# Keys and queries projected for two heads per matmul, the odd head staged through SBUF

**Profiler page.** How to read it: one execution, slowest core, us unless ns; L and a number is a source line. 1 busy time by engine, 2 the same in 40 slices (tenths; PEclk the granted TensorE clock), 3 DMA queues, 4 the chain that set the end, 5 groups by cost and what they waited for, 6 DMA issues and landing times.

```text
span 1691.5 us, 22455 instructions; the slowest of 8 cores (1668.0 to 1691.5 us)
## 1 busy us (share of the span) xinstructions
PE 1484.2 (88%) x7296; PEld 664.8 (39%) x7296; DVE 651.4 (39%) x922; ACT 622.0 (37%) x808; POOL 222.9 (13%) x224
## 2 busy tenths in 40 slices
PE   0488789999999999989849999778799999999983
PEld 0244434444444444434323444323344444444431
DVE  0456223433433343333572222125533333333455
ACT  1444046666666666578301111112211111111122
POOL 1000000000000000000012323200232333333320
PEclk8789999999999999999989999988999999999996
DMA  8332200000000000040042234093302331133014
GB/s 173 107 125 76 25 4 7 8 10 7 7 10 7 7 10 7 7 60 10 1 38 38 24 34 38 10 162 99 60 12 39 51 51 23 29 50 51 1 50 149
DMA packets 68881, 71.01 MB, mean 42 GB/s; under 512 B 29696, under 2 KB 45824, under 8 KB 68768
## 3 DMA queue, kind: packets, MB, share of 16 engines
q0 software_dynamic: 46528, 30.79, 15.1%
q1 hardware_dynamic: 22240, 38.78, 7.9%
HBM read 91.89 MB, written 8.45 MB: 59 GB/s over the span
## 4 chain that ended last, share of the span: by engine, by line
PE 78%; DVE 9%; DMA 7%; issue 3%; ACT 2%; DVEq 0%; POOL 0%; ACTq 0%; POOLq 0%; SPq 0%
PE pss L278 78%; DMA wsTb<-wsT 2%; DMA xres<-xown 2%; DVE h2T L753 1%; DVE ysb L296 1%; DVE vln L639 1%; DMA Wo<-w_o 1%; DVE hown L371 1%; DMA xbuf<-xprev 1%; ACT sq L742 1%; DMA xbuf<-xown 1%; DVE stmp L290 1%; DVE uT L290 1%; DVE vtmp L636 1%; DVE x1T L290 1%
## 5 line engine op out<-in xcount | busy, mean ns | idle before, releaser
L283 ACT ACTIVATE PT<-pss 128x1024 bf16<-128x1024 f32 (+2 forms) x480 | 382.8, 881 | 229.4 <-PE pss L278 226.6
L278 PE MATMUL pss<-hown,W 128*128 128x512 bf16 (+1 forms) x1152 | 269.2, 382 | 8.0 <-DVE KpT L296 5.0
L290 DVE TENSOR_TENSOR x1T<-pss,x1T 128x512 f32<-128x512 f32 x256 | 175.5, 691 | 243.6 <-PE pss L278 214.9
L278 PE MATMUL pss<-PT,VP 128*65 128x512 bf16 (+1 forms) x832 | 248.5, 369 | 17.0 <-DVE ysb L296 14.9
L278 PE MATMUL pss<-QpT,KpT 71*128 71x512 bf16 (+1 forms) x832 | 246.8, 370 | 1.0 <-DVE QpT L296 1.0
L278 PE MATMUL pss<-aT,W 128*128 128x512 bf16 x1024 | 229.4, 382 | 12.4 <-DVE x1T L290 12.4
L278 PE MATMUL pss<-h2T,W 128*128 128x512 bf16 x1024 | 229.3, 382 | 6.9 <-DVE x1T L290 6.9
L283 ACT ACTIVATE rl<-pss 128x512 f32<-128x512 f32 x128 | 75.6, 597 | 326.5 <-PE pss L278 326.5
L290 POOL TENSOR_TENSOR aT<-rl 128x512 bf16<-128x512 f32 x128 | 134.2, 1051 | 278.1 <-ACT rl L283 252.8
L278 PEld LDWEIGHTS pss<-hown,W 128*128 128x128 bf16 (+1 forms) x1152 | 113.1, 103 | 144.6 <-issue 31.1
L278 PEld LDWEIGHTS pss<-aT,W 128*128 128x128 bf16 x1024 | 100.5, 98 | 136.1 <-issue 17.4
(11 more groups left out here) (93 smaller groups left out, 995.3 us busy)
## 6 DMA issues: line engine op xcount, KB each, us to landing
xbuf<-xprev SPq DMA_DIRECT2D x4, 2048.0 KB, 12.2
xbuf<-xown SPq DMA_DIRECT2D x4, 2048.0 KB, 10.2
xres<-xown SPq DMA_DIRECT2D x32, 256.0 KB, 3.8
W<-w_up POOLq DMA_DIRECT2D x8, 1024.0 KB, 14.8
W<-w_down POOLq DMA_DIRECT2D x8, 1024.0 KB, 14.7
W<-w_in POOLq DMA_DIRECT2D x5, 1024.0 KB, 18.4
rec<-scr SPq DMA_DIRECT2D x32, 128.0 KB, 2.8
W<-w_in POOLq DMA_DIRECT2D x16, 256.0 KB, 7.4
```

Source lines behind the costliest of these rows:

```text
L278: S.op("pe", lambda e, a=(out, lhsT, rhs, start, stop): e.matmul(a[0], a[1], a[2], start=a[3], stop=a[4]), reads=r, writes=w)
L283: S.op("act", lambda e, a=(out, in_, func, scale): e.activation(out=a[0], in_=a[1], func=a[2], scale=a[3]), reads=r, writes=w)
L290: S.op(eng, lambda e, a=(out, in0, in1, op): e.tensor_tensor(a[0], a[1], a[2], a[3]), reads=r, writes=w)
```

**Starting point.**

| what | value |
|---|---|
| time, median of 3 runs | 1685.28 us (1678.7 to 1685.95) |
| the profiled execution's own time | 1693.07 us |
| its span on the slowest core | 1691.5 us |
| TensorE busy | 1484.2 us (88%) |
| VectorE busy | 651.4 us (39%) |
| ScalarE busy | 622.0 us (37%) |
| exponentials of the attention, 480 on ScalarE | 382.8 us |
| reciprocals of the attention, 32 on VectorE | 107.0 us, 3344 ns each |
| first score matmul, last copy of a query projection, last score matmul | 222.6, 729.9 and 790.9 us |
| the matmuls of the first norm end, the next matmul begins | 23.2 and 51.4 us |

**Computes.**

```python
h = rmsnorm(x, norm1_g)
p = h @ w_in                       # q | k | v | forget logits | u | v of the gate | gates
logf = log_sigmoid(f_logit + b_f)
c = cumsum(logf, axis=1)
logits = einsum('bqhd,bkhd->bhqk', q, k) * 64 ** -0.5
logits = logits + c[t] - c[s]      # per head, query t, key s
p = softmax(where(s <= t, logits, -inf))
y_a = einsum('bhqk,bkhd->bqhd', p, v) @ w_a
...                                # gate branch, merge, w_o, residual, MLP, final norm
```

**Patch.** The keys and queries of two heads (an even one and the next) come from one matmul with 128 weight columns instead of two with 64. The even head's half is copied from PSUM rows 0 to 63 as before; the odd head's half, on rows 64 to 127, is copied into a staging buffer in the unused upper half of `yaT`. The seven extra rows of the even head become a unit of their own with a copy of their own. For the odd head GpSimd copies the staged half into place later; its extra rows are made by a matmul over a window of 64 columns of `AK` or `AQ`, landing on rows 57 to 63, the other rows of the query side are zeroed, and its scores contract over all 128 rows. Heads 0 and 1 are both projected before the attention; an even head then has 24 units, issued during the odd head before it, and an odd head 12, issued during the even head before it, spread evenly. Apart from this, a memset of half of `wsTb` on VectorE, which needs that tile's load, moves from before stage A to after it.

```diff
-        S.op("dve", lambda e: e.memset(wsTb[64:128, :].rearrange("p (g i) -> p g i", i=128)[:, :, 0:64], 0.0),
-             reads=[B("wsTb")], writes=[B("wsTb")])
         S.op("dve", lambda e: e.memset(AK[:], 1.0), writes=[B("AK")])
         S.op("dve", lambda e: e.memset(AQ[:], 8.0), writes=[B("AQ")])
...
         stageA2b(7)
+        S.op("dve", lambda e: e.memset(wsTb[64:128, :].rearrange("p (g i) -> p g i", i=128)[:, :, 0:64], 0.0),
+             reads=[B("wsTb")], writes=[B("wsTb")])
...
-            def proj_units(h):
...
-                        for kc in range(8):
-                            mm(pss[0:64, 7 * 512:8 * 512], W[1][:, kc * 512 + h * 64:kc * 512 + h * 64 + 64],
-                               hsrc[:, kc * T + t0:kc * T + t0 + 512], kc == 0, kc == 7, [B("W1"), hB], [PB[7]])
-                        for b4 in range(4):
-                            mm(pss[64:71, 7 * 512 + b4 * 128:7 * 512 + (b4 + 1) * 128], AK4[:, ci * 4 + b4, h, :], identb[:], True, True,
-                               [B("AK"), B("identb")], [PB[7]])
-                        cp("dve", KpT[kb][0:71, ci * 512:(ci + 1) * 512], pss[0:71, 7 * 512:8 * 512], [PB[7]], [B("KpT%d" % kb)])
...
+            stg = yaT
+            def awin(A, blk, h):
+                off = 64 + (blk * 8 + h) * 7
+                return A[:, off - 57:off + 7]
+            def head_units(h):
...
+                            def u_main(kind=kind, ci=ci):
...
+                                for kc in range(8):
+                                    mm(pss[:, 7 * 512:8 * 512], wt[:, kc * 512 + p * 128:kc * 512 + (p + 1) * 128],
+                                       hsrc[:, kc * T + t0:kc * T + t0 + 512], kc == 0, kc == 7, [wB, hB], [PB[7]])
+                                cp("dve", dstA[0:64, c0:c0 + 512], pss[0:64, 7 * 512:8 * 512], [PB[7]], [dB])
+                                cp("dve", stg[64:128, sc0 + c0:sc0 + c0 + 512], pss[64:128, 7 * 512:8 * 512], [PB[7]], [sB])
+                            def u_aug(kind=kind, ci=ci):
...
+                                for b4 in range(4):
+                                    mm(pss[64:71, 7 * 512 + b4 * 128:7 * 512 + (b4 + 1) * 128], A4[:, ci * 4 + b4, hA, :], identb[:], True, True,
+                                       [AB, B("identb")], [PB[7]])
+                                cp("dve", dstA[64:71, c0:c0 + 512], pss[64:71, 7 * 512:8 * 512], [PB[7]], [dB])
...
+                            def u_b(kind=kind, ci=ci):
...
+                                cp("pool", dst[64:128, c0:c0 + 512], stg[64:128, sc0 + c0:sc0 + c0 + 512], [sB], [dB])
+                                for b4 in range(4):
+                                    mm(pss[0:64, 7 * 512 + b4 * 128:7 * 512 + (b4 + 1) * 128], awin(A, ci * 4 + b4, hB_), identb[:], True, True,
+                                       [AB, B("identb")], [PB[7]])
+                                cp("dve", dst[0:64, c0:c0 + 512], pss[0:64, 7 * 512:8 * 512], [PB[7]], [dB])
+                                if kind == "Q":
+                                    S.op("dve", lambda e, a=dst[0:57, c0:c0 + 512]: e.memset(a, 0.0), reads=[dB], writes=[dB])
...
-            for u in proj_units(0):
-                u()
+            for h0 in (0, 1):
+                for u in head_units(h0):
+                    u()
...
-            units = {h: proj_units(h) for h in range(1, NH)}
+            units = {h: head_units(h) for h in range(2, NH)}
...
-                    mm(o, Kt[0:71, j * 128:(j + 1) * 128], Qt[0:71, I * 512 + c0:(I + 1) * 512], True, not diag,
+                    r0, r1 = (0, 71) if kb == 0 else (0, 128)
+                    mm(o, Kt[r0:r1, j * 128:(j + 1) * 128], Qt[r0:r1, I * 512 + c0:(I + 1) * 512], True, not diag,
...
-                if h + 1 < NH and (k % per_head) % every == every - 1 and upos[h + 1] < len(units[h + 1]):
-                    units[h + 1][upos[h + 1]]()
-                    upos[h + 1] += 1
+                if h + 1 in units and upos[h + 1] < len(units[h + 1]):
+                    nu = len(units[h + 1])
+                    want = min(nu, ((k % per_head) + 1) * nu // max(1, per_head - 6) )
+                    while upos[h + 1] < want:
+                        units[h + 1][upos[h + 1]]()
+                        upos[h + 1] += 1
```

More of the change, by code:

```diff
@@ L209, in build @@
         wf = palloc("wf", [128, 64], BF16)
-        AK = palloc("AK", [128, 32 * 56], BF16)
-        AQ = palloc("AQ", [128, 16 * 56], BF16)
+        AK = palloc("AK", [128, 64 + 32 * 56], BF16)
+        AQ = palloc("AQ", [128, 64 + 16 * 56], BF16)
         acc = palloc("acc", [128, 8], F32)
@@ L214, in build @@
         kmask = palloc("kmask", [128, 32], F32)
-        mv16 = palloc("mv16", [128, 32], F32)
-        rs16 = palloc("rs16", [128, 16], F32)
-        st6 = palloc("st6", [128, 8], F32)
         rstd = at("rstd", [128, 512], F32, OFF_T)
@@ L232, in build @@
         tv16 = at("tv16", [128, 16], F32, sm + 832)
+        mv16 = at("mv16", [128, 32], F32, sm + 1280)
+        rs16 = at("rs16", [128, 16], F32, sm + 1408)
+        st6 = at("st6", [128, 8], F32, sm + 1472)
         W = [at("W%d" % i, [128, 4096], BF16, OFF_W + 8 * KB * i) for i in range(2)]
@@ L339, in build @@
         S.op("dve", lambda e: e.memset(acc[:], 0.0), writes=[B("acc")])
-        AK4 = AK[:, :].rearrange("p (b h c) -> p b h c", h=8, c=7)
-        AQ4 = AQ[:, :].rearrange("p (b h c) -> p b h c", h=8, c=7)
+        AK4 = AK[:, 64:].rearrange("p (b h c) -> p b h c", h=8, c=7)
+        AQ4 = AQ[:, 64:].rearrange("p (b h c) -> p b h c", h=8, c=7)
         for h in range(8):
@@ L467, in build @@
         dump("hown", hown[:, 0:512], [B("hown0")])
-        dump("AK", AK[:, :], [B("AK")])
-        dump("AQ", AQ[:, :], [B("AQ")])
+        dump("AK", AK[:, 64:], [B("AK")])
+        dump("AQ", AQ[:, 64:], [B("AQ")])
         dump("VP", VP[:, 16 * 520:17 * 520], [B("VP")])
@@ L473, in build @@
             S.reuse(B("yaT"), [B("xbuf0"), B("xbuf1")])
+            S.reuse(B("stgK"), [B("xbuf0"), B("xbuf1")])
+            S.reuse(B("stgQ"), [B("xbuf0"), B("xbuf1")])
             for i in range(2):
@@ L478, in build @@
             ld("pool", wview(W[0], 512), wsrc(w_in, C_Q, 512), B("W0"))
-            def proj_units(h):
-                units = []
[L482 to L486, removed]
-                        for kc in range(8):
-                            mm(pss[0:64, 7 * 512:8 * 512], W[1][:, kc * 512 + h * 64:kc * 512 + h * 64 + 64],
-                               hsrc[:, kc * T + t0:kc * T + t0 + 512], kc == 0, kc == 7, [B("W1"), hB], [PB[7]])
-                        for b4 in range(4):
-                            mm(pss[64:71, 7 * 512 + b4 * 128:7 * 512 + (b4 + 1) * 128], AK4[:, ci * 4 + b4, h, :], identb[:], True, True,
-                               [B("AK"), B("identb")], [PB[7]])
-                        cp("dve", KpT[kb][0:71, ci * 512:(ci + 1) * 512], pss[0:71, 7 * 512:8 * 512], [PB[7]], [B("KpT%d" % kb)])
[L494 to L505, removed]
-                return units
@@ L508, in build @@
-            for u in proj_units(0):
-                u()
+            stg = yaT
[3 more added lines that the diff above has]
+            def head_units(h):
+                units = []
+                p = h // 2
+                if h % 2 == 0:
+                    hA = h
+                    for kind, nchunk in (("K", 8), ("Q", 4)):
+                        for ci in range(nchunk):
+                            def u_main(kind=kind, ci=ci):
+                                if kind == "K":
+                                    hsrc, hB = (hprev, B("hprev%d" % ci)) if ci < 4 else (hown, B("hown%d" % (ci - 4)))
+                                    wt, wB, dstA, dB, sc0, sB = W[1], B("W1"), KpT[0], B("KpT0"), 0, B("stgK")
+                                else:
+                                    hsrc, hB = hown, B("hown%d" % ci)
+                                    wt, wB, dstA, dB, sc0, sB = W[0], B("W0"), QpT[0], B("QpT0"), 4096, B("stgQ")
+                                t0 = (ci % 4) * 512
+                                c0 = ci * 512
+                                for kc in range(8):
[4 more added lines that the diff above has]
+                            def u_aug(kind=kind, ci=ci):
+                                A4, AB, dstA, dB = (AK4, B("AK"), KpT[0], B("KpT0")) if kind == "K" else (AQ4, B("AQ"), QpT[0], B("QpT0"))
+                                c0 = ci * 512
+                                for b4 in range(4):
+                                    mm(pss[64:71, 7 * 512 + b4 * 128:7 * 512 + (b4 + 1) * 128], A4[:, ci * 4 + b4, hA, :], identb[:], True, True,
+                                       [AB, B("identb")], [PB[7]])
+                                cp("dve", dstA[64:71, c0:c0 + 512], pss[64:71, 7 * 512:8 * 512], [PB[7]], [dB])
+                            units.append(u_main)
+                            units.append(u_aug)
+                else:
+                    hB_ = h
```

(16 more changed lines are left out.)

**Predicted.** TensorE was taken to bound the attention while it carries projections, ScalarE without them. The terms -88 + 44 + 8 - 14 = -50 us gave 1635 us, 8 times in 10 between 1608 and 1662.

**Outcome.** The edit cost 0.96% of the run time.

The changed kernel takes 1700.38 us (median of 10 runs) against 1685.62 before, in a ratio of 1.0096 with a 95% interval of 1.007 to 1.0123: it is slower by about 1%. (The ratios leave disturbed executions out and the medians do not, so the two can differ by up to half a per cent.) The forecast was 1635 us.

What follows compares the result with a forecast made beforehand.

Steps and rivals of the forecast that it cites:

- the serial stretch: Projections ahead of the attention: twelve pair units at about 4.8 us and twelve head 1 units, 82 us in all, 44 more.
- the attention gives 88 us: Attention: heads 0, 2, 4 and 6 lose most projection matmuls and fall to some 52 us, saving 4 x 22 = 88 us.
- takes 8 of them back in waits: Odd heads of the attention: copies behind reciprocals of 3.3 us may hold bank 7, costing some 8 us.
- the moved memset: Start: VectorE is freed from a load landing at 38.3 us; other loads must land too, so 14 us gained.
- the odd heads: Attention heads 1, 3 and 5: they still carry 96 matmuls of 512 columns and stay near 74 us.
- The twelve units of head 1: Ahead of the attention: GpSimd and VectorE alternate on one buffer, about 2 us a unit.
- Heads 2, 4 and 6: Attention: they keep at most the small extra-row matmuls and fall to some 52 us, where ScalarE holds them.
- The way to a slower kernel that was named: Attention: 128-row scores or TensorE waiting on ScalarE bring the clock to 0.83; kernel near 1725 us; chance of slower 0.05.

**Why the prediction was wrong.**

The main cause of the measured outcome is the serial stretch ahead of the attention. Two heads are now projected there instead of one. Each of the twelve chunks goes through a single PSUM bank twice, with three VectorE copies where there was one, and with TensorE waiting for them its clock falls to half. The stretch grew from 40.4 to 100.4 us, more than the 40 us that the attention saved and the 9 us of the earlier start. With the eight banks taken in turn in this stretch alone it took 43.6 us and the kernel 1648.33, which is faster than before.

The forecast was a sum: the attention gives 88 us and takes 8 of them back in waits, the serial stretch costs 44, the moved memset gives 14, in all 50 us gained. Measured by stage it was 40 gained, 60 lost and 9 gained. Of the 65 us between the forecast and the measured time, two places hold most, about 55: the clock at which the matmuls of the serial stretch were priced, about 20 us, and the length of the heads, where waits for VectorE were put at 8 us in all and three heads were priced at ScalarE's pace alone, about 35 us.

- That the odd heads keep all projection matmuls, and only the others become shorter, held. Head 0, which now carries none, took 50.0 us where 52 was said.
- The serial stretch was put at 82 us, from copies and round trips at full clock, and took 100.4. The round trips were counted rightly: with matmuls that nobody reads filling the waits, the clock was 0.98 and the stretch took 80.7 us. The twelve units of head 1, in which GpSimd and VectorE take turns on one buffer, came out a little shorter, at 1.6 us each where 2 were said. The step that failed here is that the matmul time was taken from a unit at full clock, 1.89 us, although the sum itself said that TensorE would wait for more than half of each unit; it took 3.57 us. This is about 20 us of the error.
- The odd heads were to stay near 74 us, with 8 us in all for copies behind the reciprocals. They took 82.4, some 27 us more in all than before. The mechanism was named and its size was too small, the second step that failed. A 3.35 us reciprocal ahead of the copies stops TensorE for 2.4 us, and a multiplication that waits for a DMA, which the forecast did not name, for 2.1. With the units kept clear of the reciprocals, and the multiplication later, these heads took 79.3 us. The other 6 us a head are waits for VectorE's copies too: TensorE is busy no longer than in a head before (71 us), but waits 7.5 us for VectorE in one head instead of 1.5. That the greater number of copies makes these waits was not tried by a run.
- Heads 2, 4 and 6 were put at 52 us, bound by ScalarE, and took 57.9. This is the third step that failed: ScalarE's 48 us did not bind them alone. TensorE is busy 53 of 57 us there, in part because it runs at half clock for some microseconds. The timeline of head 2 on TensorE shows where that begins:

```profile
411.29 0.38 PE L278 MATMUL pss<-PT,VP 128*65 128x512 bf16 x1
413.35 0.38 PE L278 MATMUL pss<-identb,AK 128*64 128x128 bf16 x4 [1.68 <-DVE KpT L296]
...
415.34 1.06 PE L278 MATMUL pss<-QpT,KpT 71*128 71x512 bf16 x2
...
421.40 0.62 PE L278 MATMUL pss<-QpT,KpT 71*128 71x512 bf16 x2
```

  Soon after a wait of 1.68 us for a copy, two score matmuls take 1.06 us instead of 0.60, until 421.4, and the clock record of this core has half clock from 414.6 to 421.4. With the units kept clear of the reciprocals, and the multiplication later, these heads took 54.5 us. How much of the gain is the clock and how much the shorter waits was not separated. Together the odd heads and these three are about 35 us of the error, the 8 us that were counted taken off.
- The moved memset was to give 14 us. The projections began 9 us earlier, and 8 with the memset moved alone in the kernel before. VectorE then waits for the mask's load, which lands at 29.6 us, as had been said. The first norm went on 12 us earlier, and 3 of these were lost again before the projections; the forecast was 5 us too hopeful.
- The way to a slower kernel that was named, scores over 128 rows or ScalarE's lead bringing down the clock through the whole attention, is not what happened. Head 1, with scores over 128 rows, ran at 0.98, and at 1.00 with the units placed otherwise. The clock was low for long only in the stretch ahead. Inside the attention of the profiled core it fell once in each of the heads 1, 2, 3, 4, 6 and 7, over 71 rows and over 128, for 3.4 to 10.2 us. The 128 rows cost TensorE nothing: it was busy 71.58 us in head 1 and 71.58 in a head before.

**What to carry to other kernels.**

Work that is moved out of an interleaved loop into a serial stretch ahead of it loses its cover: there, count the round trips through each PSUM bank, and give the stretch the banks that the loop does not use yet. Banks help only where the bank is what is waited for: the units in which GpSimd and VectorE write one buffer by turns took 1.61 us with one bank and 1.53 with eight. Price matmuls that stand between waits at the lower clock, unless a row with the same waits shows the higher one. When a bank's copies are split into more pieces on a queue that also holds long instructions, place the units by what stands in that queue, not evenly.

**What the runs showed of the hardware.**

- The half clock does not need long pauses. In the stretch ahead of the attention of the changed kernel no wait of TensorE was longer than 1.73 us, with 1.73 and 1.01 us in turn in each chunk of the first part, and the clock of the profiled core stayed at half for 78 us. In the kernel before, one wait of 1.01 us per unit of 3.2 us left it at 0.96. Nor does one longer pause always bring it down: in head 1 a wait of 2.44 us left it full, while in head 2 it fell soon after a wait of 1.68 us. Adding 168 matmuls, whose output nobody reads, in the waits brought the kernel from 1700.38 to 1676.57 us.
- A copy out of PSUM costs the same for few partitions as for many: 0.69 us for 7 rows of 512, 0.68 for 64 and 0.69 for 71. The three copies of 64, 64 and 7 rows that took the place of one of 71 therefore cost three times as much.
- Two score matmuls of 512 columns took 0.59 us over 128 rows and 0.60 over 71, both at full clock.
